# Fill of the RWKV recurrence and gates of y: VectorE's order of work changed in a trunk layer on eight cores

### What does this kernel compute?

```python
h = rms_norm(x, norm_pre[l]) * (1.0 + scale) + shift
u = h @ w_in[l]
q, k, v, f_logit, z_rwkv, p_pool, g = jnp.split(u, IN_IDX, axis=-1)
y_fox = fox_attention(q, k, v, f_logit, ...)      # softmax(q k^T + cum[t] - cum[s]), 8 heads
y_rwkv = rwkv7_time_mix(z_rwkv, ...)              # S_t = S_{t-1}(diag(w_t) - kk^T (a*kk)) + v_t^T k_t
y_pool = multiscale_pool(p_pool, ...)
y = jnp.concatenate([y_fox, y_rwkv, y_pool], axis=-1) * jax.nn.silu(g)
x = x + gate * rms_norm(y @ w_out[l], norm_post[l])
```

### What does the change do?

In step -2 VectorE does block 0's `forward_corner` and block 2's running sums ahead of block 1's masks. `decay_rows` moves from the end of step -2 to step -1, between block 2's masks and block 1's `forward_rows`. The eight gate pieces of `y` stood at 32, 30, 27, 25, 22, 20, 17 and 15 units from the end and now stand at 31, 29, 22, 20, 18, 16, 14 and 12.

```diff
--- before.py
+++ after.py
@@ -1952,14 +1952,16 @@
                 start_inverse(n + 1)
             if n != -1 and there(n + 2):
                 forward_rows(n + 2)
+            if n == -2:
+                forward_corner(n + 2)
+                running_sums(n + 4)
             if there(n + 3):
                 masked(n + 3, 0, abr[:, (n + 3) % 3], rbr, b_mm, b_d)
                 masked(n + 3, 1, abr[:, (n + 3) % 3], rbr, b_mm, b_d)
-            if n == -2:
-                running_sums(n + 4)
             if n == -1:
+                decay_rows()
                 forward_rows(n + 2)
-            if there(n + 2):
+            if n != -2 and there(n + 2):
                 forward_corner(n + 2)
             if n == BLOCKS - 1:
                 maxima(dve, 4)
@@ -1993,8 +1995,6 @@
                 for g, wn in enumerate(WINDOWS):
                     hs = rows(g)
                     ts(pwb[hs, g // 2, :], pwb[hs, g // 2, :], 1.0 / wn, None, ALU.mult).then_inc(pw_set, 1)
-            if n == -2:
-                decay_rows()
             if n == 0:
                 dve.wait_ge(post_in, 16)
                 tt(m.gate[:], m.gate[:], m.wo[:, 0, :], ALU.mult).then_inc(gate_d, 1)
@@ -2105,7 +2105,7 @@
 
     HALF = DM // 2
     LAST = (H - 2) * HD
-    GATES_AT = {NQK - 32 + 5 * i // 2: divmod(i, CB) for i in range(2 * CB)}
+    GATES_AT = {NQK - back: divmod(i, CB) for i, back in enumerate((31, 29, 22, 20, 18, 16, 14, 12))}
     y = m.y
 
     def free_slot(t, slot):
```

### Where does the old version spend its time?

One profiled execution on the slowest core, in us unless ns is written; L12 is line 12 of the kernel. 1 busy time (PEld: TensorE's weight loads), 2 busy tenths in 40 slices (PEclk: granted clock), 3 DMA queues, 4 the chain that ended last, 5 costly groups with the idle time before them and its releaser, 6 DMA issues. The chain is left out here.

```text
span 1485.8 us, 29228 instructions; the slowest of 8 cores (1471.2 to 1485.8 us)
## 1 busy us (share of the span) xinstructions
PE 1368.9 (92%) x11499; PEld 1003.6 (68%) x11499; DVE 985.5 (66%) x1780; ACT 738.5 (50%) x1397; POOL 452.9 (30%) x599
## 2 busy tenths in 40 slices
PE   5787989999999999999998469999999998999997
PEld 4783364855557464855556258988988995888863
DVE  2876665625554555625532788989989868999972
ACT  1432323333333333333312857888888655777751
POOL 1012403023031213023011432223223222888841
PEclk9999999999999999999999558999999999999998
DMA  7971121121212213121111322223112143956101
GB/s 242 306 262 57 58 75 68 48 89 58 93 57 62 96 49 108 47 89 58 37 57 58 93 47 65 64 67 83 41 37 47 22 103 84 214 131 176 59 2 57
DMA packets 106325, 128.73 MB, mean 87 GB/s; under 512 B 49574, under 2 KB 84489, under 8 KB 101545
## 3 DMA queue, kind: packets, MB, share of 16 engines
q1 hardware_dynamic: 105965, 126.79, 28.7%
q0 software_dynamic: 224, 0.08, 0.2%
HBM read 90.83 MB, written 36.00 MB: 85 GB/s over the span
## 5 line engine op out<-in xcount | busy, mean ns | idle before, releaser
L511 PE MATMUL pmm<-hh,wh 128*128 128x512 f16 (+2 forms) x824 | 263.0, 333 | 17.4 <-ACT hh L588 8.3
L511 PE MATMUL pmm<-hh,wl 128*128 128x512 f16 (+2 forms) x824 | 262.7, 332 | 0.0
L511 PE MATMUL pmm<-hl,wh 128*128 128x512 f16 (+2 forms) x824 | 262.7, 333 | 0.0
L700 DVE RECIPROCAL stdb<-stdb 128x512 f32<-128x512 f32 (+1 forms) x48 | 122.5, 2553 | 140.5 <-ACT stdb L638 140.5
L798 POOL CAST stage<-qn 128x512 f16<-128x512 f32 (+1 forms) x48 | 24.1, 503 | 491.3 <-DVE qn L706 491.3
L2290 ACT ACTIVATE p<-psc,kfac,sc 128x512 f32<-128x512 f32 x160 | 124.1, 777 | 42.3 <-PE psc L2380 41.6
L511 PEld LDWEIGHTS pmm<-hh,wh 128*128 128x128 f16 x824 | 81.0, 98 | 90.8 <-ACT hh L588 13.4
L2265 POOL TENSOR_TENSOR plo<-p 128x512 f16<-128x512 f32 x116 | 133.0, 1173 | 13.3 <-ACT p L2290 13.1
L511 PEld LDWEIGHTS pmm<-hl,wh 128*128 128x128 f16 x824 | 81.0, 98 | 74.3 <-issue 12.7
L511 PEld LDWEIGHTS pmm<-hh,wl 128*128 128x128 f16 x824 | 81.1, 98 | 68.6 <-issue 2.8
L2476 DVE TENSOR_REDUCE kfac<-pm 128x1 f32<-128x512 f32 x160 | 104.7, 682 | 13.2 <-PE pm L2339 11.9
(11 more groups left out here) (393 smaller groups left out, 3491.6 us busy)
## 6 DMA issues: line engine op xcount, KB each, us to landing
xt<-in_x SPq DMA_DIRECT2D x32, 512.0 KB, 6.7
wst<-in_w_in SPq DMA_DIRECT2D x8, 1860.0 KB, 20.2
adaw<-in_ada_w SPq DMA_DIRECT2D x8, 1536.0 KB, 14.7
scratch_z<-stage SPq DMA_DIRECT2D x40, 256.0 KB, 2.0
scratch_v<-vst SPq DMA_DIRECT2D x8, 1040.0 KB, 5.4
v<-scratch_v SPq DMA_DIRECT2D x8, 1040.0 KB
scratch_k<-stage SPq DMA_DIRECT2D x32, 256.0 KB, 2.6
zf<-scratch_z SPq DMA_DIRECT2D x16, 256.0 KB, 2.6
```

Source lines behind the costliest of these rows:

```text
L511: mm = nc.tensor.matmul(out, lhs(l, k), rhs(r, k), start=(k == 0 and c == 0), stop=(k == KT - 1 and c == 2))
L700: nc.vector.reciprocal(stdb[:, t], stdb[:, t]).then_inc(qk_rec, 1)
```

### What were the times without the change?

| what | before |
|---|---|
| median of 3 runs (lowest, highest) | 1487.8 us (1485.73, 1608.55) |
| the profiled execution | 1487.54 us, span 1485.8 us |
| spans of the eight cores | 1471.2 to 1485.8 us |
| PE busy | 1368.9 us (92%) |
| DVE busy | 985.5 us (66%) |
| ACT busy | 738.5 us (50%) |
| POOL busy | 452.9 us (30%) |
| granted TensorE clock, cores | 0.964 to 0.969 |

### Did it help?

Change in run time: +0.39%.

The changed kernel took 1491.44 us in the median of 9 runs (1487.89 to 1493.99), beside 1486.34 us of the kernel before in its 9 runs. The ratio is 1.0039, with an interval of 1.0029 to 1.0048: 4.3 to 7.1 us slower. A few executions in which the cores of one die ran at a lower clock are left out of the ratios; they explain highest times such as 1608.55 us of the kernel before.

The account below looks back on a forecast made before the run. The prediction took VectorE and SyncE's queue to bound the recurrence's fill, and TensorE the blocks behind and the last attention heads. Its sum was 1487.8 + 6.9 (fill) - 1 (gates) = 1493.7 us, range 1487 to 1501 us.

Parts of the forecast that it names:

- The inverse leaves 3.7 us later, not 3.6 us earlier.: Recurrence's fill: SyncE's eight issues, waiting for the second block's masks, start near 863.6, so the inverse leaves near 867.2, not 863.53.
- The decay rows cost 3.2 us: Fill, before the first block's widening: rows of 4.2 us meet 1.04 us of VectorE's spare time, costing about 3.2 us.
- The TensorE-bound blocks behind carry the delay on.: Recurrence blocks after the fill: TensorE bounds them, so they carry on the fill's 6.9 us.
- The gate pieces of `y`, moved away from head 7's row of maxima, give back 1 us.: Kernel's end: TensorE waited 1.7 us for head 7's row; moved gates may return 1 us, the rest meeting the last subtractions.
- A later rise of TensorE's clock may add.: After a broken fill, TensorE's clock might rise later, adding some us; not in the sum, no chance of its own given.
- The sum, 5.9 us, 1493.7 us.: Whole kernel: 1487.8 us, plus 6.9 us in the fill, minus 1 us at the end, gives 1493.7 us.
- The strongest case for the other side: Fill and end: inverse out 3.6 us sooner, decay rows in slack, row's wait gone; about 1483 us, no own chance given.

### Why was the prediction right in direction and range, and which terms were off?

The main cause of the measured 5.1 us (1486.34 to 1491.44 us) is the order of SyncE's list of DMAs. VectorE computes the first block's inverse corner sooner, but SyncE sends the second block's diagonal first, and that waits for the second block's masks, which the change moved back behind the corner. With only the corner and the running sums moved, the first transpose of the inverse came 36.0 us after a fixed mark (VectorE's first product into `bt`, which lies ahead of all that the change touches) instead of 32.3 us, and the first right side (L1653), where the chain over the blocks begins, 3.7 us later. The smaller part is VectorE's decay rows, which now stand in front of its widening of the first block's inverse: TensorE waited 1.6 us for that widening with the rows alone moved, 2.5 us in the whole change, and not at all before. Timed, the corner's part alone (1.0001 to 1.0027) and the rows' part alone (1.0003 to 1.0026) have the same ratio of 1.0014, so it is the traces that rank the two and not the times. With the whole change and the inverse put first in SyncE's list, the transpose came at 29.8 us, and the kernel's ratio to the kernel before was 0.9999 (0.9987 to 1.0011), against 1.0039 of the change.

- *The inverse leaves 3.7 us later, not 3.6 us earlier.* Right: the first transpose, which waits for it, came at 36.1 against 32.3 us, 3.8 us later on the mean of eight cores. By its parts the number is in part luck. The second block's masks ended 5.3 us later and not 5.8, as the running sums ahead of them took 1.35 us in their new place and not 2.33; SyncE's eight issues took 3.6 to 5.1 us, 4.3 on the mean, and not 3.65. The two misses nearly cancel. The corner itself came 3.0 us sooner and not 3.6, as its product L1842 took 1.60 us instead of 1.08 (last section).
- *The decay rows cost 3.2 us: 4.2 us, the time that they took before, less 1.04 us that VectorE had to spare in their new place.* The mechanism was right, the size was off, because the 4.2 us held a wait. In the kernel before, one of the six small operations (L1919) took 2.07 us, from 867.04 us, while GpSimd was in a product and a memset; moved, the same operation takes 0.29 us and all six 2.4 us. Moved alone they cost 1.6 to 1.9 us between cores whose clock rose at a like place, and 1.2 us by the means of eight cores. In the whole change the step's part is 6.3 us less the 3.7 us of the corner, 2.6 us. That this is near 3.2 us is luck: a collision with GpSimd, which the prediction did not have, adds 0.95 us to it (last section).
- *The TensorE-bound blocks behind carry the delay on.* Right: 6.3 us at the first right side and 6.6 us at the recurrence's last output product.
- *The gate pieces of `y`, moved away from head 7's row of maxima, give back 1 us.* Wrong in size. TensorE's wait for that row did fall, from 1.7 to 0.9 us, and the row came 1.4 us sooner after row 6's. But the gate pieces moved towards the last 16 units, where VectorE has half of the subtractions, and from row 7 to the end the kernel took 1.0 to 1.7 us more. TensorE's waits for `plo`, for an evacuation and for the scaled `y` rose there from 3.6 to 4.6 us. What remained was 0.1 us: a shift of a wait, not a gain. The gates alone were not run.
- *A later rise of TensorE's clock may add.* It added little in the profiled executions. The granted clock after the first transpose was 0.50, which is 1.2 GHz, before and after. It rose to 1.00, which is 2.4 GHz, ahead of the first right side on four cores and behind it on the other four, in both kernels. From the first right side to the first solve (L1663) the eight cores took 4.0 us before and 4.1 us after on the mean, 3.1 us where the clock had risen and up to 5.7 us where it had not. One execution of each kernel cannot show more.
- *The sum, 5.9 us, 1493.7 us.* The traces' terms are 3.7, 2.6, 0.3 in the later blocks and -0.1 us, in all 6.5 us. The stretch from the last output product to row 6, which the change leaves alone, takes 137.0 to 142.8 us on single cores and is left out of that. The timed difference is 5.1 us with 4.3 to 7.1 us as its interval, so they agree. The predicted 1493.7 us stands above the measured 1491.44 us also because it began from 1487.8 us, the median of three runs, where nine gave 1486.34 us. The time lies in the range of 1487 to 1501 us.

The strongest case for the other side, that the inverse leaves 3.6 us sooner and 1483 us result, did not come even with the inverse put first in SyncE's list: the first transpose came 2.5 us sooner than in the kernel before, and TensorE's new wait for the widened block, 2.5 to 3.7 us, took it back. On seven of eight cores VectorE had idled 0.45 to 1.58 us ahead of that widening for the second block's diagonal, which now left second.

### What carries over to other kernels?

When one engine's work is moved forward so that a transfer can start sooner, read the list of the engine that issues the transfer. SyncE's issues went out in the order of its program here, and an earlier entry that waits for the work just moved back can turn the gain into a loss: the corner came 3.0 us sooner and the transpose of its inverse 3.8 us later. Swapping the two entries helps only as far as the other one can wait. Price a moved group of small operations by their durations where nothing else runs beside them, not by the gap that they filled, and then ask what they will run beside. Moving work off one waiting place near the end of a kernel only pays if the place that it goes to has room: compare the sum of all waits, not the one aimed at.

### What did the runs show of the hardware?

In this kernel a product of VectorE with both inputs in SBUF lasts up to twice its time when GpSimd starts a product just ahead of it. VectorE's product L1840 (64x512, two inputs in SBUF) took 1.02 us in the kernel before (second block, core 6) and 1.97 us in the changed kernel on core 0, from 881.18 us. VectorE's timeline of the kernel before has:

```profile
876.97 1.02 DVE L1840 TENSOR_TENSOR dp<-dA,dX 64x512 f32<-64x512 f32 x1
```

GpSimd's timeline of the changed kernel, core 0, has:

```profile
855.50 1.26 POOL L1192 TENSOR_TENSOR kfac<-zf,kfac 128x512 f32<-128x512 f32 x1 [0.49 <-ACT kfac L1320]
...
881.01 1.26 POOL L1192 TENSOR_TENSOR kfac<-zf,kfac 128x512 f32<-128x512 f32 x1 [14.56 <-ACT kfac L1320]
```

At the second line GpSimd began 0.17 us ahead of VectorE and ended at 882.27, and 1.97 us is close to the wait for that end (1.09 us) plus the product's own 1.02 us. The product takes 1.96 to 1.98 us on all eight cores of the changed kernel, and 1.01 or 1.02 us on all eight of the kernel with the decay rows alone moved. In that kernel VectorE began 0.06 us ahead, and the other side paid. GpSimd's timeline of it, core 4, where VectorE's product had begun at 875.67 us:

```profile
875.73 2.10 POOL L1192 TENSOR_TENSOR kfac<-zf,kfac 128x512 f32<-128x512 f32 x1 [9.78 <-ACT kfac L1320]
```

There L1840 kept its 1.02 us. The size follows how far ahead GpSimd began. With the whole change and the inverse first in SyncE's list, the same product took 1.98 us on the core where GpSimd was 0.17 us ahead, 1.71 us on a core where it was 0.48 us ahead, and 1.01 us on the five cores where GpSimd had already ended. The first line above is the same meeting in the first block's corner: VectorE's product L1842 began 0.59 us behind it, at 856.09 us, and took 1.60 us instead of the 1.08 us of the kernel before.

The Trainium skill, page "SBUF — State Buffer", section "SBUF: two separate sides", says that the two engines have a port pair in common that is "an exclusive lock, not a bandwidth split", taken for the whole instruction by whichever starts first, when VectorE's operation has two SBUF inputs and GpSimd's reads SBUF. These traces agree, with 1.97 against 1.02 us on the one side and 2.10 against 1.26 us on the other. A shift of VectorE's work by 2.4 us can thus cost 1 us more or less than its own length, depending on whom it meets.

This is why the two parts of the change do not simply add up. TensorE's wait for the widened block was 1.6 us with the decay rows alone moved and 2.5 us in the whole change, on all eight cores of each, and the 0.9 us between them is the collision of L1840 (0.95 us). The means of eight cores at the first right side show more, 3.7 and 1.0 us alone and 6.3 us together. That comes from TensorE's clock: it rose ahead of the first right side on seven cores with the decay rows alone moved, and on four of eight in the kernel before, in the changed kernel and with the corner alone moved. On the cores where it rose only behind the first right side, the stretch from the first transpose to the first right side is 27.7 us in the kernel before and with the corner alone, 29.6 us with the decay rows alone (one core) and 30.5 us with both, so the decay rows cost 1.9 us alone and 2.8 us with the corner, and the difference is again 0.9 us.
